# Feed-forward products that read and write their 512 columns in another order

## Chip, core and metric

The kernel runs on one core of one Trainium2 chip. The metric is the time of one execution on the device in microseconds (us); the median of three runs of the kernel before is 964.36 us (963.77 to 964.75).

## What is computed

Two blocks over 256 tokens of width 1024, in float32. The first block has two layers, each a mixer (layer 0 an mLSTM, layer 1 a windowed attention) and then a gated feed-forward network; the second block is a pair of causal attentions with a projection around them. The change touches only the feed-forward networks:

```
D_FF = 2816
def swiglu(h, w_in, w_out):
    gu = h @ w_in                                # 256 x 1024 @ 1024 x 5632
    gate, up = gu[..., :D_FF], gu[..., D_FF:]
    return (jax.nn.silu(gate) * up) @ w_out      # 256 x 2816 @ 2816 x 1024
for i in range(2):
    x = x + mixer(rmsnorm(x, norm_mix_w[i]))
    x = x + swiglu(rmsnorm(x, norm_ffn_w[i]), ffn_w_in[i], ffn_w_out[i])
```

## The kernel before

Every engine runs a program of its own, written out by hand, and waits for the others on semaphores. Each float32 operand is split into a high and a low part of type float32r (`w_hi`, `w_lo`, `x_hi`, `x_lo`, and so on): ScalarE writes the high part, VectorE the difference. A product is then three matmuls into the same PSUM bank, made by the helper `mm3` (its matmuls are lines L452, L453 and L454 of the profile): high times high, high times low, low times high. In each the first operand is stationary and is loaded into the array anew, and the second one moves through it.

The hidden width of the feed-forward is cut into 11 parts of 256, f = 0 to 10. Part f needs one chunk of `w_in` (1024 rows, 256 gate and 256 up columns, so 512 columns beside each other) and two units of `w_out` (128 rows of 1024 columns each). A chunk lies as 8 rows of 512 columns in one of the two slots of `w_hi` and `w_lo`, a unit as 1024 columns in a slot of `s_hi` and `s_lo`.

- `up(f)`: for each half of the tokens (r = 0, 1) and each of 8 k-tiles an `mm3` with 128 tokens of `x_hi`/`x_lo` stationary and the chunk's 512 columns moving, summed in the bank `acc[b_]`: 48 matmuls. Columns 0 to 255 of the bank are the gate, 256 to 511 the up part; ScalarE and VectorE read them afterwards (`ffn_nat`, L1414 and L2068).
- `turn(f - 1)`: four transposes of the previous part's result on TensorE (L732), in the middle of `up(f)` at r = 0 and k = 4; ScalarE and VectorE split the outcome into `ffh` and `ffl` (tiles `g_hi` and `g_lo` in the profile).
- `down(f)`: for two k-tiles, two token halves and two halves of the output's columns an `mm3` with `ffh`/`ffl` stationary and 512 columns of `s_hi`/`s_lo` moving, summed over all f in banks 4 to 7: 24 matmuls.

A step of the loop is thus `up(f)` and `down(f - 1)`, 72 matmuls of 512 columns and four transposes. f = 0 of the up products is made by `first`, and f = 10 of the down products by `last_down`. SyncE loads the next chunk and units as the slots of the raw weights come free.

A row of `x_hi` has 272 elements (1088 bytes), a row of `w_hi` 512 (2048 bytes). The output projection of a mixer, outside this change, runs the same three matmuls of 512 moving columns with `y_hi` and `y_lo` stationary (tiles `s_hi` and `s_lo` in the profile), whose rows are 256 elements (1024 bytes).

Of the kernel before, what the change touches and what calls it, by code (L numbers as in the profile page):

```python
# [26 lines left out]
P = 128  # L27
# [5 lines left out]
KT = D // P  # L33
CH = 512
# [130 lines left out]
def two_blocks(nc, w_main, w_side, params, rows, c_l0, c_l1, c_b2, ident_d, x_d, x_t, meta_d, pos_d, out_d):  # L165
    ctx = ExitStack()
    with ctx:
# [6 lines left out]
        bank = [ctx.enter_context(nc.psum_tensor(f"bank{i}", [P, 512], F32)) for i in range(8)]  # L174
        acc, tp = bank[0:2], bank[2:4]
# [7 lines left out]
        w_hi = sb("w_hi", [P, 2, KT, CH], F32R)  # L183
        w_lo = sb("w_lo", [P, 2, KT, CH], F32R)
        s_raw = sb("s_raw", [P, 2, D])
        s_hi = sb("s_hi", [P, 2, D], F32R)
        s_lo = sb("s_lo", [P, 2, D], F32R)
        h = sb("h", [P, R, D])
        x_hi = sb("x_hi", [P, KT, L], F32R)
        x_lo = sb("x_lo", [P, KT, L], F32R)  # L190
# [26 lines left out]
        ffh = g_hi[:, 0:512].rearrange("p (k t) -> p k t", k=2)  # L217
        ffl = g_lo[:, 0:512].rearrange("p (k t) -> p k t", k=2)
# [230 lines left out]
        def _(pe):  # L449
            def mm3(out, ah, al, bh, bl, first, last):  # L450

                pe.matmul(out, ah, bh, start=first, stop=False)  # L452
                pe.matmul(out, ah, bl, start=False, stop=False)  # L453
                return pe.matmul(out, al, bh, start=False, stop=last)  # L454
# [126 lines left out]
            for k in range(KT):  # L581
                ins = mm3(bank[5][:, 0:S], s_hi[:, 0, k * P:(k + 1) * P], s_lo[:, 0, k * P:(k + 1) * P],
                          x_hi[:, k, M:L], x_lo[:, k, M:L], k == 0, k == KT - 1)
            ins.then_inc(gates_ps, 1)
            for k0 in (0, KT // 2):
                for i in range(2):
                    for k in range(k0, k0 + KT // 2):
                        ins = halves_tile(C_MK, None, 2 * i, k, to=bank[6 + i])
# [8 lines left out]
            for c in range(2):  # L597
                for r in range(R):
                    part_a(C_MV + c, ("mv", c, r), r, 0, KT)
                    if c == 0:  # L600
# [5 lines left out]
                        for hh in range(H0):  # L606
                            ins = pe.transpose(bank[4][:, hh * P:(hh + 1) * P], mkT[:, hh, r * P:(r + 1) * P], ident[:, :])
# [4 lines left out]
            for d in range(2):  # L612
                for r in range(R):
                    a = (d * R + r) * H0
                    pe.transpose(bank[5][:, a:a + H0], row_c[0:H0, d, r * P:(r + 1) * P], ident[0:H0, 0:H0])
                    pe.transpose(bank[5][:, 16 + a:16 + a + H0], row_e[0:H0, d, r * P:(r + 1) * P], ident[0:H0, 0:H0])
            for d in range(2):
                ins = pe.transpose(bank[5][:, 32 + d * H0:32 + (d + 1) * H0], row_w[0:H0, d, :], ident[0:H0, 0:H0])
# [3 lines left out]
            for hh in range(H0):  # L622
# [14 lines left out]
                for r in range(R):  # L637
                    ins = pe.matmul(bank[4][:, r * P:(r + 1) * P], mkT[:, hh, r * P:(r + 1) * P],
                                    mqT[:, hh, r * P:(r + 1) * P], start=True, stop=True)
# [23 lines left out]
                for r in range(R):  # L663
                    for d in range(2):
# [9 lines left out]
                        ins = pe.matmul(b[:, 0:VW], m_sd[:, d, r, :], v_aug[:, r, hh, :], start=True, stop=not second)  # L674
                        if second:
                            pe.wait_ge(c_ok, 2 * hh + d + 1)
                            pe.wait_ge(qi_ok, hh + 1)
                            ins = pe.matmul(b[:, 0:VW], m_qi[:, d, :], m_c[:, d, :], start=False, stop=True)
# [27 lines left out]
            def ffn(layer, mixer, next_st):  # L706
                name, c0, u0 = f"ffn{layer}", C_FFN[layer], U_DOWN[layer]
                n0 = USE[(name, 0, 0)]

                def up(f, j, transposes):  # L710

                    slot = (c0 + j) % 2
                    for r in range(R):
                        b_ = (n0 + r) % 2
                        pe.wait_ge(acc_free[b_], (n0 + r) // 2 + f)
                        for k in range(KT):
                            if r == 0 and k % 4 == 0:
                                pe.wait_ge(w_lo_ok, 2 * (c0 + f) + k // 4 + 1)
                            if transposes and r == 0 and k == 4:
                                turn(f - 1)  # L720
                            cols = tok_cols(r)
                            ins = mm3(acc[b_][:, :], x_hi[:, k, cols], x_lo[:, k, cols],
                                      w_hi[:, slot, k, :], w_lo[:, slot, k, :], k == 0, k == KT - 1)
                        ins.then_inc(acc_ready[b_], 1)

                def turn(f):

                    for r in range(R):
                        pe.wait_ge(acc_free[(n0 + r) % 2], (n0 + r) // 2 + f + 1)
                    for ks in range(2):  # L730
                        for r in range(R):
                            ins = pe.transpose(bank[2][:, ks * S + r * P:ks * S + (r + 1) * P],  # L732
                                               ffn_nat[:, 1, r, ks * P:(ks + 1) * P], ident[:, :])
                    ins.then_inc(g_tp, 1)

                def down(f, parts=(0, 1), first=False):
                    pe.wait_ge(g_lo_ok, FB * layer + f + 1)
                    for ks in parts:
                        slot = (u0 + ks) % 2
                        pe.wait_ge(s_lo_ok, u0 + 2 * f + ks + 1)  # L740
                        for r in range(R):
                            for cc in range(2):
                                ins = mm3(bank[4 + 2 * r + cc][:, :], ffh[:, ks, r * P:(r + 1) * P],
                                          ffl[:, ks, r * P:(r + 1) * P], s_hi[:, slot, cc * CH:(cc + 1) * CH],
                                          s_lo[:, slot, cc * CH:(cc + 1) * CH], first and ks == 0, False)
                        ins.then_inc(s_used, 1)

                def last_down(f):

                    pe.wait_ge(g_lo_ok, FB * layer + f + 1)  # L750
                    for cc in range(2):
                        cols = slice(cc * CH, (cc + 1) * CH)
                        for ks in range(2):
                            pe.wait_ge(s_lo_ok, u0 + 2 * f + ks + 1)
                            if ks:
                                wh, wl = last_sh[:, 2 * cc:2 * cc + 2, :], last_sl[:, 2 * cc:2 * cc + 2, :]
                            else:
                                wh, wl = s_hi[:, u0 % 2, cols], s_lo[:, u0 % 2, cols]
                            for r in range(R):
                                if (cc, ks, r) == (1, 1, 1):  # L760
                                    pe.wait_ge(h_half, layer + 1)
                                    to_stationary(next_st, residual_rows, None, 0, ks=range(2))
                                ins = mm3(bank[4 + 2 * r + cc][:, :], last_gh[:, ks, r * P:(r + 1) * P],
                                          last_gl[:, ks, r * P:(r + 1) * P], wh, wl, False, ks == 1)
                        ins.then_inc(s_used, 1)


                def first(k, r):
                    if k % 4 == 0:
                        pe.wait_ge(w_lo_ok, 2 * c0 + k // 4 + 1)  # L770
                    cols = tok_cols(r)
                    ins = mm3(acc[(n0 + r) % 2][:, :], x_hi[:, k, cols], x_lo[:, k, cols],
                              w_hi[:, c0 % 2, k, :], w_lo[:, c0 % 2, k, :], k == 0, k == KT - 1)
                    if k == KT - 1:
                        ins.then_inc(acc_ready[(n0 + r) % 2], 1)

                pe.wait_ge(acc_free[n0 % 2], n0 // 2)
                for k in range(KT - 2):
                    st_wait(f"f{layer}", k)
                    if k == 2:  # L780
                        evacuated((mixer, 1, 0), (mixer, 1, 1))
                    to_stationary(f"f{layer}", residual_rows, None, 0, ks=(k + 2,))
                    for r in range(R):
                        if (k, r) == (0, 1):
                            pe.wait_ge(acc_free[(n0 + 1) % 2], (n0 + 1) // 2)
                        first(k, r)
                st_wait(f"f{layer}")
                for r in range(R):
                    for k in (KT - 2, KT - 1):
                        first(k, r)  # L790
                up(1, 1, True)
                down(0, first=True)
                up(2, 2, True)
                down(1)
                with pe.Fori(1, (FB - 1) // 2 - 1) as i:
                    up(2 * i + 1, 1, True)
                    down(2 * i)
                    up(2 * i + 2, 2, True)
                    down(2 * i + 1)
                up(FB - 2, 1, True)  # L800
                down(FB - 3)
                up(FB - 1, 2, True)
                down(FB - 2, (0,))
                turn(FB - 1)
                down(FB - 2, (1,))
                last_down(FB - 1)
# [24 lines left out]
            for r in range(R):  # L831
                ins = pe.transpose(bank[6][:, r * P:(r + 1) * P], stat[:, 24 + r:25 + r].to_broadcast([P, P]), ident[:, :])
# [81 lines left out]
            for k in range(KT):  # L914
                ins = pe.transpose(bank[6][:, k * M:(k + 1) * M], um[0:M, k * P:(k + 1) * P], ident[0:M, 0:M])
# [1751 lines left out]
```

## Time and profile before

| What | Value |
|---|---|
| Median of three runs | 964.36 us |
| Span of the profiled execution | 963.6 us |
| TensorE matmuls, busy | 939.2 us (97%) |
| TensorE weight loads, busy | 779.7 us (81%) |
| VectorE busy | 585.4 us (61%) |
| ScalarE busy | 479.5 us (50%) |
| DMA | 150.30 MB, mean 156 GB/s |

Busy time of TensorE counts a matmul to its modelled end, and matmuls overlap; how far they follow one another is read from their starts. The profile gives the span of the profiled execution as its only time; the median of the runs lies 0.8 us above it.

### The profile page before, as it was taken

What the parts mean: (1) busy time and instruction counts of PE and PEld (TensorE: products, weight loads), DVE (VectorE), ACT (ScalarE), POOL (GpSimd) and SP (SyncE); (2) the same over time, 40 slices, a digit from 0 to 9 for tenths busy, and PEclk for the clock granted to TensorE, in tenths of its full rate; (3) what the DMA queues carried; (4) which work ended last, traced back from release to release, by engine and by line L of the source; (5) the groups of instructions that cost most, each with busy time, mean ns of one, the idle gap of its engine ahead of it and who ended that gap; (6) DMA issues with size and microseconds to landing.
All of it is one profiled execution on the core that took longest, in us unless ns stands there. A gap on an engine that the chain in (4) does not pass through costs nothing.

```text
span 963.6 us, 13667 instructions
## 1 busy us (share of the span) xinstructions
PE 939.2 (97%) x5035; PEld 779.7 (81%) x5035; DVE 585.4 (61%) x1078; ACT 479.5 (50%) x770; POOL 24.7 (3%) x39
## 2 busy tenths in 40 slices
PE   6999899999999999999999999999999999999996
PEld 6877678888888899878888888889987878878775
DVE  5866857655454678566463644877665556565665
ACT  6565556353443548454443434685344454445442
POOL 0014200000000000000000000000000000000000
PEclk9999999999999999999999999999999999999999
DMA  8542345545546322246546364232423242533441
GB/s 301 211 178 85 103 179 218 209 184 190 201 154 236 134 88 89 88 171 244 194 163 229 131 243 154 85 131 99 165 93 127 88 162 101 175 130 130 166 166 44
DMA packets 25607, 150.30 MB, mean 156 GB/s; under 512 B 3024, under 2 KB 3152, under 8 KB 11344
## 3 DMA queue, kind: packets, MB, share of 16 engines
q1 hardware_dynamic: 24912, 147.44, 41.9%
q0 software_dynamic: 640, 2.11, 0.7%
q8 instruction: 36, 0.59, 0.2%
q14 instruction: 19, 0.16, 0.0%
HBM read 148.50 MB, written 1.05 MB: 155 GB/s over the span
## 4 chain that ended last, share of the span: by engine, by line
PE 84%; DVE 7%; ACT 3%; DMA 3%; DVEq 1%; issue 1%; SPq 0%; ACTq 0%
PE bank L452 24%; PE bank L453 24%; PE bank L454 23%; DMA w_raw<-w_main_dram 3%; DVE w_lo L1808 2%; PE bank L523 1%; PE bank L1009 1%; PE bank L732 1%; DVE arena L2195 1%; PE bank L1024 1%; PE bank L1062 1%; PE bank L870 1%; PE bank L1044 1%; PE bank L1045 1%; PE bank L846 1%
## 5 line engine op out<-in xcount | busy, mean ns | idle before, releaser
L452 PE MATMUL bank<-w_hi,x_hi 128*128 128x512 f32 (+2 forms) x648 | 262.6, 405 | 1.7 <-DVE x_lo L1747 0.9
L453 PE MATMUL bank<-w_lo,x_hi 128*128 128x512 f32 (+2 forms) x648 | 253.9, 392 | 0.0
L454 PE MATMUL bank<-w_hi,x_lo 128*128 128x512 f32 (+2 forms) x648 | 252.2, 389 | 0.0
L452 PEld LDWEIGHTS bank<-w_hi,x_hi 128*128 128x128 f32 x648 | 122.2, 189 | 33.3 <-issue 5.6
L1722 DVE TENSOR_TENSOR w_lo<-w_raw,w_hi 128x2048 fp32r<-128x2048 f32 x50 | 114.4, 2292 | 57.0 <-ACT w_hi L1212 56.5
L454 PEld LDWEIGHTS bank<-w_hi,x_lo 128*128 128x128 f32 x648 | 121.7, 188 | 27.2
L453 PEld LDWEIGHTS bank<-w_lo,x_hi 128*128 128x128 f32 x648 | 122.0, 188 | 22.3
L1212 ACT ACTIVATE w_hi<-w_raw 128x2048 fp32r<-128x2048 f32 x54 | 103.2, 1917 | 58.1 <-DMA w_raw<-w_main_dram 52.0
L1808 DVE TENSOR_TENSOR w_lo<-w_raw,w_hi 128x2048 fp32r<-128x2048 f32 x51 | 116.2, 2283 | 4.8 <-ACT w_hi L1273 4.7
L1273 ACT ACTIVATE w_hi<-w_raw 128x2048 fp32r<-128x2048 f32 x50 | 94.9, 1907 | 14.7 <-DMA w_raw<-w_main_dram 14.2
L452 PE MATMUL bank<-x_hi,w_hi 128*128 128x256 f32 (+1 forms) x272 | 80.4, 296 | 8.9 <-DVE w_lo L1818 8.6
L1414 ACT ACTIVATE ffn_nat<-bank,stat 128x256 f32<-128x256 f32 x44 | 20.9, 474 | 136.9 <-PE bank L454 136.9
L2068 DVE SCALAR_TENSOR_TENSOR ffn_nat<-bank,stat,ffn_nat 128x256 f32<-128x256 f32 x44 | 21.1, 482 | 104.2 <-ACT ffn_nat L1414 104.1
L454 PE MATMUL bank<-x_hi,w_lo 128*128 128x256 f32 (+1 forms) x272 | 77.8, 286 | 0.0
L453 PE MATMUL bank<-x_lo,w_hi 128*128 128x256 f32 (+1 forms) x272 | 77.8, 286 | 0.0
L1490 ACT ACTIVATE arena<-arena,small 128x144 f32<-128x144 f32 x64 | 29.5, 461 | 76.4 <-DVE small L2172 76.4
L452 PE MATMUL bank<-s_hi,g_hi 128*128 128x512 f32 x166 | 65.4, 394 | 0.5 <-ACT arena L1233 0.4
L454 PE MATMUL bank<-s_hi,g_lo 128*128 128x512 f32 x166 | 65.4, 394 | 0.0
L453 PE MATMUL bank<-s_lo,g_hi 128*128 128x512 f32 x166 | 65.3, 393 | 0.0
L452 PEld LDWEIGHTS bank<-x_hi,w_hi 128*128 128x128 f32 x272 | 52.5, 193 | 12.4 <-issue 11.5
L452 PE MATMUL bank<-w_hi,s_hi 128*128 128x512 f32 x128 | 53.1, 415 | 0.7 <-DVE h L1999 0.4
L453 PEld LDWEIGHTS bank<-x_lo,w_hi 128*128 128x128 f32 x272 | 52.6, 193 | 0.0
(357 smaller groups left out, 1452.4 us busy)
## 6 DMA issues: line engine op xcount, KB each, us to landing
w_raw<-w_main_dram SPq DMA_DIRECT2D x111, 1024.0 KB, 4.9
s_raw<-w_side_dram SPq DMA_DIRECT2D x51, 512.0 KB, 4.2
w_raw<-w_main_dram SPq DMA_DIRECT2D x2, 512.0 KB, 6.7
h<-x_dram SPq DMA_DIRECT2D x2, 512.0 KB, 10.9
arena<-rows_dram POOLq DMA_DIRECT2D x2, 512.0 KB, 4.1
arena<-x_t_dram SPq DMA_DIRECT2D x1, 768.0 KB, 7.3
out_dram<-arena SPq DMA_DIRECT2D x1, 512.0 KB, 2.6
out_dram<-arena SPq DMA_DIRECT2D x2, 256.0 KB, 2.1
```

Source lines behind the costliest of these rows:

```text
L452: pe.matmul(out, ah, bh, start=first, stop=False)
L453: pe.matmul(out, ah, bl, start=False, stop=False)
L454: return pe.matmul(out, al, bh, start=False, stop=last)
L523: ins = pe.transpose(b[:, M + r * P:M + (r + 1) * P], src(r, k), ident[:, :])
L732: ins = pe.transpose(bank[2][:, ks * S + r * P:ks * S + (r + 1) * P], ffn_nat[:, 1, r, ks * P:(ks + 1) * P], ident[:, :])
L1212: act.activation(w_hi[:, slot, 4 * g:4 * g + 4, :], w_raw[:, g, :, :], ACT.Copy).then_inc(w_hi_ok, 1)
L1273: act.activation(w_hi[:, slot, 4 * g:4 * g + 4, :], w_raw[:, g, :, :], ACT.Copy).then_inc(w_hi_ok, 1)
L1414: act.activation(ffn_nat[:, 0, r, :], acc[(n0 + r) % 2][:, 0:256], ACT.Silu, scale=stat[:, 24 + r:25 + r]).then_inc(silu_ok, 1)
L1490: ins = act.activation(tiles(r), tiles(r), ACT.Exp, bias=small[:, s0 + 2 + r:s0 + 3 + r], accum_out=small[:, s0 + 4 + r:s0 + 5 + r])
L1722: dve.tensor_tensor(w_lo[:, slot, 4 * g:4 * g + 4, :], w_raw[:, g, :, :], w_hi[:, slot, 4 * g:4 * g + 4, :], ALU.subtract).then_inc(w_lo_o ...
L1808: dve.tensor_tensor(w_lo[:, slot, 4 * g:4 * g + 4, :], w_raw[:, g, :, :], w_hi[:, slot, 4 * g:4 * g + 4, :], ALU.subtract).then_inc(w_lo_o ...
L2068: dve.scalar_tensor_tensor(out=ffn_nat[:, 1, r, :], in0=acc[b_][:, 256:512], scalar=root_col(r), in1=ffn_nat[:, 0, r, :], op0=ALU.mult, op ...
```

## The change

The moving operand and the output of the loop's matmuls are seen through the same rearranged access pattern, so that each column still goes to its own place, but the columns are read and written in another order. `lines` cuts the 512 columns into `a` equal blocks and takes four columns (16 bytes) of each block in turn: from two halves in layer 0 (columns 0-3, 256-259, 4-7, 260-263, ...), from four quarters in layer 1 (0-3, 128-131, 256-259, 384-387, 4-7, ...). `blocks` does this for the down products of layer 0 with eight columns (32 bytes) from two halves, and leaves layer 1 as it is. The stationary operands, the number and the order of the instructions on every engine, and their waits stay the same. `first` and `last_down` are not touched.

```
+                def lines(t):
+
+                    return t.rearrange("p (a g e) -> p g a e", a=4 if layer else 2, e=4)
+
+                def blocks(t):
+
+                    return t.rearrange("p (a g e) -> p g a e", a=2, e=8) if layer == 0 else t
+
                 def up(f, j, transposes):
...
                             cols = tok_cols(r)
-                            ins = mm3(acc[b_][:, :], x_hi[:, k, cols], x_lo[:, k, cols],
-                                      w_hi[:, slot, k, :], w_lo[:, slot, k, :], k == 0, k == KT - 1)
+                            ins = mm3(lines(acc[b_][:, :]), x_hi[:, k, cols], x_lo[:, k, cols],
+                                      lines(w_hi[:, slot, k, :]), lines(w_lo[:, slot, k, :]), k == 0, k == KT - 1)
...
                             for cc in range(2):
-                                ins = mm3(bank[4 + 2 * r + cc][:, :], ffh[:, ks, r * P:(r + 1) * P],
-                                          ffl[:, ks, r * P:(r + 1) * P], s_hi[:, slot, cc * CH:(cc + 1) * CH],
-                                          s_lo[:, slot, cc * CH:(cc + 1) * CH], first and ks == 0, False)
+                                ins = mm3(blocks(bank[4 + 2 * r + cc][:, :]), ffh[:, ks, r * P:(r + 1) * P],
+                                          ffl[:, ks, r * P:(r + 1) * P], blocks(s_hi[:, slot, cc * CH:(cc + 1) * CH]),
+                                          blocks(s_lo[:, slot, cc * CH:(cc + 1) * CH]), first and ks == 0, False)
```

## Rows read from the trace of the kernel before

**Rows 1.** The page: span, busy time and share of each engine, granted clock by slice.

```profile
span 963.6 us, 13667 instructions
...
PE 939.2 (97%) x5035; PEld 779.7 (81%) x5035; DVE 585.4 (61%) x1078; ACT 479.5 (50%) x770; POOL 24.7 (3%) x39
...
PEclk9999999999999999999999999999999999999999
```

**Rows 2.** The loop's step in two layers: start, length, matmuls of TensorE (timeline).

```profile
200.07 0.60 PE L732 MATMUL bank<-ident,ffn_nat 128*128 128x128 f32 x4
...
217.17 0.60 PE L732 MATMUL bank<-ident,ffn_nat 128*128 128x128 f32 x4
...
217.84 0.40 PE L453 MATMUL bank<-w_lo,x_hi 128*128 128x512 f32 x1
...
432.77 0.60 PE L732 MATMUL bank<-ident,ffn_nat 128*128 128x128 f32 x4
...
586.67 0.60 PE L732 MATMUL bank<-ident,ffn_nat 128*128 128x128 f32 x4
```

**Rows 3.** Two steps of the loop: stretch, length, busy us of each engine, clock, DMA.

```profile
149.00:166.10 17.10, 17.10 (x79) 13.92 (x78) 10.76 (x9) 9.96 (x9) 0.00 (x0) 1.00 0.71 262
200.30:217.40 17.10, 17.10 (x79) 13.92 (x78) 9.42 (x9) 7.59 (x8) 0.00 (x0) 1.00 0.49 184
```

**Rows 4.** Down products within one step: first of 24, and the matmul behind them.

```profile
208.85 0.39 PE L452 MATMUL bank<-s_hi,g_hi 128*128 128x512 f32 x1
...
214.39 0.39 PE L452 MATMUL bank<-w_hi,x_hi 128*128 128x512 f32 x1
```

**Rows 5.** Matmuls of 256 moving columns, ahead of 15 us and behind it (22 and 42 apart).

```profile
8.97 0.41 PE L453 MATMUL bank<-x_lo,w_hi 128*128 128x256 f32 x1
...
13.66 0.41 PE L454 MATMUL bank<-x_hi,w_lo 128*128 128x256 f32 x1
...
14.99 0.28 PE L452 MATMUL bank<-x_hi,w_hi 128*128 128x256 f32 x1
...
19.96 0.28 PE L452 MATMUL bank<-x_hi,w_hi 128*128 128x256 f32 x1
```

**Rows 6.** Mixer's output projection, 512 moving columns: two matmuls, 12 apart.

```profile
129.23 0.39 PE L454 MATMUL bank<-w_hi,s_lo 128*128 128x512 f32 x1
...
131.95 0.40 PE L454 MATMUL bank<-w_hi,s_lo 128*128 128x512 f32 x1
```

**Rows 7.** Weight loads of 48 columns and the matmuls of 512 behind them.

```profile
706.05 0.12 PEld L491 LDWEIGHTS bank<-w_lo,g_hi 128*48 128x48 f32 x1
...
706.05 0.39 PE L490 MATMUL bank<-w_hi,g_hi 128*48 128x512 f32 x1
...
707.65 0.40 PE L491 MATMUL bank<-w_lo,g_hi 128*48 128x512 f32 x1
```

**Rows 8.** The last down products: moving operand of two runs of 256, then contiguous.

```profile
318.87 0.40 PE L452 MATMUL bank<-x_hi 128*128 128x512 f32 x1
...
320.27 0.39 PE L452 MATMUL bank<-s_hi,x_hi 128*128 128x512 f32 x1
...
321.65 0.39 PE L452 MATMUL bank<-x_hi 128*128 128x512 f32 x1
```

**Rows 9.** Four plain float32 matmuls of 512 columns, and the start behind them.

```profile
728.88 1.98 PE L1062 MATMUL bank<-arena 128*128 128x512 f32 x4 [0.33 <-ACT arena L1658]
730.70 0.87 PE L1009 MATMUL bank<-arena 128*128 128x144 f32 x4
```

**Rows 10.** VectorE within the step: the parts that TensorE needs next.

```profile
198.75 2.29 DVE L1722 TENSOR_TENSOR w_lo<-w_raw,w_hi 128x2048 fp32r<-128x2048 f32 x1 [0.16 <-ACT w_hi L1212]
200.96 2.35 DVE L2089 TENSOR_TENSOR s_lo<-s_raw,s_hi 128x1024 fp32r<-128x1024 f32 x2
203.23 0.69 DVE L2073 TENSOR_TENSOR g_lo<-bank,g_hi 128x512 fp32r<-128x512 f32 x1
```

## The prediction

> **What bounds the kernel now.** I read the page first. Of a span of 963.6 us, TensorE's matmuls fill 939.2, VectorE 585.4 and ScalarE 479.5, and the granted clock stands at its full level in every slice [rows 1]. Then the timeline of the feed-forward loops. A step of the loop begins with the four transposes of L732; from one such start to the next, 200.07 to 217.17, are 17.10 us, and in layer 1 nine steps fill 432.77 to 586.67, which is 17.10 us again for each [rows 2]. In both stretches by engine TensorE is busy for 17.10 of 17.10 us. The DMA's share differs (0.71 and 0.49), VectorE's and ScalarE's work too, and the step stays as long [rows 3]. So TensorE alone sets the loop, and nothing that the other engines do beside it reaches it. The other engines are early by much: the low part of the hidden values (`g_lo`) is ready at 203.23 + 0.69 = 203.92 and the side weights at 203.31 [rows 10], and the down products that need them begin at 208.85 [rows 4]; the second half of the main chunk is ready at 201.04 [rows 10] and is first used at 214.39 [rows 4].
>
> What the reader is to see next is the distance between starts. The four transposes and the first matmul behind them take 217.84 - 217.17 = 0.67 us [rows 2]; the other 71 matmuls of 512 columns take 17.10 - 0.67 = 16.43 us, 231.4 ns each. The 24 down products among them take 214.39 - 208.85 = 5.54 us, 230.8 each [rows 4]; the 47 up products take the other 10.89 us, 231.7 each. 512 columns at 2.4 GHz are 213.3 ns. So each matmul takes 17.5 to 18.4 ns more than its columns.
>
> Where do these come from? At 1.2 GHz, before 15 us, 22 matmuls of 256 columns take 4.69 us, 213.2 ns each, just their columns; at 2.4 GHz 42 of them take 4.97 us, 118.3 ns against 106.7 for the columns [rows 5]. So the surplus appears only when float32r columns are read at the full rate. It is not the weight load's length: in a stretch where each load fetches 48 columns, seven matmuls take 1.60 us, 228.6 ns each [rows 7]. But it does depend on where the stationary operand lies: in the output projection of the mixer, with the same 512 moving columns, twelve matmuls take 2.72 us, 226.7 ns each [rows 6]. There the stationary tiles lie 1024 bytes apart, in the loop 1088 (`x_hi`). I take that as two parts: 226.7 - 213.3 = 13.4 ns that every such matmul has, and 5.0 ns (up) or 4.1 ns (down) that come and go with how the read of the moving operand and that of the next weights meet.
>
> **The change part by part.** No instruction, wait or transfer is added, removed or moved; each changed matmul still streams 512 columns. Counted from the loops: up in layer 0, 10 parts x 48 = 480 (lines of four from two halves); up in layer 1, 480 (from four quarters); down in layer 0, 10 x 24 = 240 (lines of eight from two halves). Down in layer 1 keeps its order. That makes 1200 matmuls. What counts is the new distance between starts for each of the three patterns, and no row shows any of them, so each is bounded.
>
> *From below (a gain).* The whole surplus could go: 960 x (231.7 - 213.3) + 240 x (230.8 - 213.3) = 17.7 + 4.2 = 21.9 us. If only the part that comes and goes does: 960 x 5.0 + 240 x 4.1 = 4.8 + 1.0 = 5.8 us.
>
> *From above (a loss).* The dearest way in which 512 columns are read in this trace is plain float32: four in 730.70 - 728.88 = 1.82 us, 455 ns each [rows 9]. At that price 1200 matmuls would lose 1200 x (455 - 231.5) = 268 us. The nearest row to a broken order is one break: in the last down products six matmuls whose moving operand is two runs of 256 take 1.40 us, 233.3 ns each, and the next six, contiguous, 1.38 us, 230.0 each [rows 8]. The difference of 3.3 ns is no larger than what two starts of the same kind differ by, so a single break costs between nothing and 3 ns. The new patterns have 127 breaks for each up product and 63 for each down product, 960 x 127 + 240 x 63 = 137,040 in all.
>
> *The value I take.* In the old order both reads walk forward through memory at different speeds, the moving one four columns in 1.67 ns, and where they meet depends on the address of each tile. In the new order the moving read stays near each address twice (halves) or four times (quarters) as long, with partners 1024 or 512 bytes off, and its walk slows from twice the pace of the weight load to the same pace or half of it. That should leave fewer meetings, so I take the part that comes and goes as saved and the constant part as kept: 226.7 ns, the lowest sustained distance that this trace shows for 512 float32r columns [rows 6]. The terms are 480 x 5.0 = 2.4 us in layer 0's up, 2.4 us in layer 1's up, 240 x 4.1 = 1.0 us in layer 0's down: 5.8 us.
>
> **How much of it reaches the end.** All of it: TensorE waits for nobody in the loop, and would not begin to. A step shorter by 72 x 5 ns = 0.35 us, or by 72 x 18 = 1.3 us with the whole surplus gone, stands against 4.9 us between `g_lo` and its use [rows 4, 10]. The loads follow the freeing of slots, which follows TensorE. ScalarE and VectorE read the banks in the old, contiguous order, as the output is rearranged with the input; their work is as before. So against the profiled execution: 963.6 - 5.8 = 957.8 us of span; the median of the runs is 0.8 above the span, so 958.6 us.
>
> **What the skill says.** The Trainium skill ("TensorE: Matmul & The Clock Gate", Back-to-back issue gap) puts the distance of matmuls at N / 2.4 + 2.5 ns, 215.8 for 512 columns; the rows above show 226.7 to 231.7, so here the measurement decides, and the page's value would mean an estimated gain of 1200 x 15.7 ns = 19 us if the new order reached it.
>
> **The rivals.**
> 1. *The whole surplus goes* (21.9 us, 942.5). For it: the surplus exists only at the full reading rate [rows 5], so it is in the delivery of the moving data, which is what changes. Against it: even where the address pattern is kindest, 13.4 ns stay [rows 6].
> 2. *Nothing changes* (964.4, within 2 us). The surplus may be a limit on bytes delivered: the same 2048 bytes per partition come through the same port, and whole lines of four stay together. For it: one break in the order shows no clear cost [rows 8], and loads of 48 columns left the surplus nearly as it was [rows 7], so meetings with the weights may weigh little.
> 3. *Each break costs, and the kernel is slower.* Place: the read of the moving operand, or the write into PSUM, which now jumps 1024 or 512 bytes after every 16. Price: one period of the 2.4 GHz clock, 0.417 ns, for each of 137,040 breaks is 57 us, 1021 us. It decides from a small price on: 5.8 us / 137,040 = 0.04 ns a break eats what I forecast. For it: every up product has 127 breaks, and one costs up to 3 ns by the rows. Against it: single breaks show no cost above scatter [rows 8]. Partly covered breaks, at a third of a period, would give 19 us, 983 us.
>
> The Trainium skill ("PSUM — Partial Sum Buffer", Specifications) says that any access to PSUM that is not contiguous slows matmuls significantly, and that speaks for rival 3. Another page of the Trainium skill ("Advanced Engine Details and Errata", Memory Cachelines) asks only for two accesses to a 16-byte SBUF line in a row and for pairs of neighbours in PSUM, both of which the new patterns keep; that speaks for rival 2. No row here has a PSUM output in short runs, so the trace settles neither.
>
> **How the numbers follow.** Forecast (the varying part saved, 952 to 962): 0.45. Rival 1: 0.12. Rival 2: 0.15. Rival 3: 0.28, of which about half above 984. What a measurement of this kernel tells from no change is about 0.2%, 1.9 us: faster 0.45 + 0.12 = 0.57, same 0.15, slower 0.28. The time is that of the likeliest case, 958.6 us, whose own range is 952 to 962. The range over the cases runs from 944 (most of rival 1) to 984 (the covered breaks of rival 3) and leaves out some 0.05 below and 0.14 above.
>
> **What would show it.** The distance between starts in the loop: 17.10 us a step before; 17.10 - 0.35 = 16.75 in layer 0, and 16.86 in layer 1, where only the 48 up products gain. Up products at 226 to 227 ns, spread less than before, prove the forecast; 216 rival 1; 231 rival 2; 250 and more rival 3, where the down products of layer 0 with half the breaks should lose half as much. The down products of layer 1 must stay at 230.8. I am wrong if the three patterns differ in sign, which my single mechanism doesn't allow, or if TensorE begins to wait in the loop.

## Result and profile after

The changed kernel takes 994.13 us (median; 993.99 to 994.27) against 964.07 us for the kernel before on the same chip: a ratio of 1.0312 with a 95% interval of 1.0298 to 1.0325, 30 us slower. I had forecast 958.6.

The page of the changed kernel, with the rows that answer to [rows 1]:

```profile
span 992.4 us, 13667 instructions
...
PE 968.5 (98%) x5035; PEld 782.4 (79%) x5035; DVE 586.0 (59%) x1078; ACT 479.7 (48%) x770; POOL 24.8 (2%) x39
...
PEclk9999999999999999999999999999999999999999
```

TensorE is busy for 29 us more, every other engine for as long as before, and the clock is the same. The timeline of one step of the loop in each layer of the changed kernel, which answers to [rows 2, 4]; in each layer the rows are the first transpose (L740), the up products at r = 1 from k = 4 on, the first of the 24 down products, the first up product behind them, and the next step's first transpose:

```profile
202.42 0.27 PE L740 MATMUL bank<-ident,ffn_nat 128*128 128x128 f32 x1
...
208.91 0.42 PE L452 MATMUL bank<-w_hi,x_hi 128*128 128x512 f32 x1
...
211.94 0.41 PE L452 MATMUL bank<-s_hi,g_hi 128*128 128x512 f32 x1
...
217.79 0.41 PE L452 MATMUL bank<-w_hi,x_hi 128*128 128x512 f32 x1
...
220.81 0.27 PE L740 MATMUL bank<-ident,ffn_nat 128*128 128x128 f32 x1
...
500.96 0.27 PE L740 MATMUL bank<-ident,ffn_nat 128*128 128x128 f32 x1
...
507.80 0.44 PE L452 MATMUL bank<-w_hi,x_hi 128*128 128x512 f32 x1
...
511.00 0.41 PE L452 MATMUL bank<-s_hi,g_hi 128*128 128x512 f32 x1
...
516.57 0.44 PE L452 MATMUL bank<-w_hi,x_hi 128*128 128x512 f32 x1
...
519.78 0.28 PE L740 MATMUL bank<-ident,ffn_nat 128*128 128x128 f32 x1
```

The step is 220.81 - 202.42 = 18.39 us in layer 0 and 519.78 - 500.96 = 18.82 in layer 1 (18.85 in the mean), where both were 17.10. The 24 down products take 217.79 - 211.94 = 5.85 us in layer 0, 243.8 ns each, and 5.57 us in layer 1, 232.1 each, where their order is the old one. The 12 up products from 208.91 to 211.94 take 252.5 ns each; from 507.80 to 511.00 they take 266.7. The means over the inner steps of the loop, per matmul, are:

| Matmuls | Read order | Before | After | Count | Cost, us |
|---|---|---|---|---|---|
| up, layer 0 | two halves by 4 | 231.7 | 252.4 | 480 | 9.9 |
| up, layer 1 | four quarters by 4 | 231.7 | 268.0 | 480 | 17.4 |
| down, layer 0 | two halves by 8 | 230.6 | 243.5 | 240 | 3.1 |

The sum is 30.4 us; the medians differ by 30.1. That is the whole loss: nothing waits in the loop, as a busy share of the step shows, here for two stretches of the changed kernel (stretch, length, busy us of PE, PEld, DVE, ACT, POOL, clock, DMA), which answer to [rows 3]:

```profile
200.00:218.40 18.40, 18.40 (x78) 14.05 (x77) 8.43 (x8) 7.25 (x8) 0.00 (x0) 1.00 0.47 172
501.00:519.80 18.80, 18.80 (x78) 14.10 (x77) 8.42 (x8) 7.21 (x7) 0.00 (x0) 1.00 0.44 167
```

### The profile page after: what moved, and what is told of

Read it like the earlier page. It is cut to its first block, busy times and chain, and to the rows that moved or that the text cites. A ratio compares the mean times of both kernels' runs of the same rounds, so it can differ in the third digit from the quotient of the medians.

```text
span 992.4 us, 13667 instructions
## 1 busy us (share of the span) xinstructions
PE 968.5 (98%) x5035; PEld 782.4 (79%) x5035; DVE 586.0 (59%) x1078; ACT 479.7 (48%) x770; POOL 24.8 (2%) x39
## 4 chain that ended last, share of the span: by engine, by line
PE 85%; DVE 7%; ACT 3%; DMA 2%; DVEq 1%; issue 1%; SPq 0%; ACTq 0%
PE bank L452 25%; PE bank L454 24%; PE bank L453 24%; DVE w_lo L1816 2%; DMA w_raw<-w_main_dram 2%; PE bank L523 1%; PE bank L1017 1%; PE bank L740 1%; DVE arena L2203 1%; PE bank L1032 1%; PE bank L1070 1%; PE bank L878 1%; PE bank L1053 1%; PE bank L1052 1%; PE bank L854 1%
## 5 line engine op out<-in xcount | busy, mean ns | idle before, releaser
L452 PE MATMUL bank<-w_hi,x_hi 128*128 128x512 f32 (+2 forms) x648 | 272.6, 421 | 1.8 <-DVE x_lo L1755 1.0
L454 PE MATMUL bank<-w_hi,x_lo 128*128 128x512 f32 (+2 forms) x648 | 263.7, 407 | 0.0
L453 PE MATMUL bank<-w_lo,x_hi 128*128 128x512 f32 (+2 forms) x648 | 262.8, 405 | 0.0
L453 PEld LDWEIGHTS bank<-w_lo,x_hi 128*128 128x128 f32 x648 | 123.1, 190 | 30.4
```

## Experiments

In the runs with groups, a figure is the mean distance between the starts of successive matmuls of a group (11 or 12 of them in a step), over the inner steps of the loop, in one profiled execution. Groups with the contiguous read and the stationary tile in its old place lie between 230.0 and 235.5 ns, so a difference of up to 5 ns between two groups is not yet one of their orders.

**1. Only the read, only the write.**

```
-  mm3(lines(acc[b_][:, :]), ..., lines(w_hi[:, slot, k, :]), ...)      # changed kernel
+  mm3(acc[b_][:, :], ..., lines(w_hi[:, slot, k, :]), ...)             # e1_read_only
+  mm3(lines(acc[b_][:, :]), ..., w_hi[:, slot, k, :], ...)             # e2_write_only
```

The down products of layer 0 are changed alike.

> The changed kernel with only the read of the moving operand in the new order; the output is written contiguously, so columns land in other places than they should (the result is scrambled, the work is the same). The changed kernel's distances between starts are about 251 and 256 ns (layer 0 up, two halves by four), 268 (layer 1 up, four quarters by four) and 243.5 (layer 0 down, two halves by eight), against 231 before. Theory R (the breaks cost in the read of the moving operand): all of this stays, 994 us. Theory W (they cost in the write into PSUM): 231 everywhere, 964 us. Theory B (each side has a share): between, and with the second run the two losses add up to 30 us.

> The changed kernel with only the output in PSUM in the new order; the moving operand is read contiguously, so columns land in other places (the result is scrambled, the work is the same). Theory R: 964 us, 231 ns between starts everywhere. Theory W: 994 us, with 251 to 268 ns. Theory B: between, and the losses of the two runs add up to 30 us.

Measured: only the read 994.33 us (ratio 1.0315, 1.0298 to 1.0332), only the write 964.08 us (0.9999, 0.9990 to 1.0009). The first transposes of two successive steps in layer 1, with only the read changed, and with only the write changed:

```profile
500.92 0.28 PE L740 MATMUL bank<-ident,ffn_nat 128*128 128x128 f32 x1
...
519.78 0.27 PE L740 MATMUL bank<-ident,ffn_nat 128*128 128x128 f32 x1
```

```profile
483.50 0.27 PE L740 MATMUL bank<-ident,ffn_nat 128*128 128x128 f32 x1
...
500.60 0.27 PE L740 MATMUL bank<-ident,ffn_nat 128*128 128x128 f32 x1
```

18.86 us against 17.10, the step of before. All of the loss is in the read of the moving operand; where the output goes in PSUM, in runs of 16 or 32 bytes, costs nothing. The Trainium skill ("PSUM — Partial Sum Buffer", Specifications) says that an access which is not contiguous slows matmuls significantly; here it does not. The next experiments therefore change the read alone.

**2. Is it the number of breaks?** Other patterns, one for each group of matmuls.

```
+  def lines(t, r):
+      a, e = ((2, 8), (2, 16), (4, 8), (4, 16))[2 * layer + r]
+  def blocks(t, cc):
+      a, e = ((4, 4), (2, 4), (8, 4), (2, 32))[2 * layer + cc]
```

> The changed kernel with other patterns, input and output alike, read by matmul group: layer 0 up, two halves by 8 columns (r = 0) and by 16 (r = 1); layer 1 up, four quarters by 8 (r = 0) and by 16 (r = 1); down products of layer 0, four quarters by 4 (first 512 columns) and two halves by 4 (second); of layer 1, eight parts by 4 (first) and two halves by 32 (second). Theory N (each break of the run has one price, about 0.17 to 0.2 ns): two halves by 8, 16, 32 give 243, 237, 234 and four quarters by 8 and 16 the same 243 and 237, eight parts by 4 some 253. Theory P (the number of parts counts too, as how often neighbours in order fall on the same place of the memory): four quarters cost more than two halves at the same run length, as 268 against 253 at four columns, some 250 at eight, and eight parts by 4 more than 275. In the down products a pattern costs what it costs in the up products.

Measured, in ns: two halves by 4, 8, 16, 32 columns: 253.4, 243.7, 240.1, 238.1. Four quarters by 4, 8, 16: 266.6, 232.3, 233.9. Eight parts by 4: 274.9. Both theories fail. Between two halves fewer breaks help, but even the 15 breaks of runs of 32 columns leave some 7 ns over the contiguous read; four quarters by 8 have the 63 breaks of two halves by 8 and cost nothing. The 233.9 for four quarters by 16 is the mean of 231.3 at k 0 to 3 and 236.5 at k 4 to 7. The 24 up products of layer 1 at r = 1, four quarters by 16, from the first row to the second:

```profile
498.90 0.40 PE L452 MATMUL bank<-w_hi,x_hi 128*128 128x512 f32 x1
...
504.52 0.44 PE L452 MATMUL bank<-s_hi,g_hi 128*128 128x512 f32 x1
```

5.62 us for 24, 234.2 ns each.

**3. Is it the load of the next weights, or the place of the stationary tile?** Three runs. In the first, with the old order of the read, the stationary tile of the up products stays the same (in layer 1 for four k at a time). In the second, the new order is read at k 0 to 3 of the up products alone and the output is contiguous, and at r = 0 only 32 of the 128 stationary columns are loaded. In the third, with the old order again, the stationary tile stays the same and begins at another place.

```
+  kx = k - k % 4 if layer else 0                                        # e4_same_stationary, x_hi[:, kx, cols]
+  cols = slice(tok_cols(r).start, tok_cols(r).start + (P if r else 32)) # e5_short_load
+  at = (32, 112)[r] if layer else (64, 128)[r]                          # e8b_stationary_place, x_hi[:, 0, at:at + P]
```

> The kernel before, with the old order, but the up products of the loop take their stationary tile from k-tile 0 of x for all eight k (layer 0), or from k-tile 0 for k = 0 to 3 and k-tile 4 for k = 4 to 7 (layer 1); the result is another, the work is the same. My prediction's reading (the part of the distance that comes and goes depends on where the stationary tile lies, 1088 bytes apart): both layers fall from 231.7 to 226.7 ns, 960 x 5 = 4.8 us, 959.5 us, and layer 1 does as layer 0, since rows 0 and 4 lie 4352 = 17 x 256 bytes apart. Rival (the distances vary for another reason, such as the moving operand's place): 231.7 ns and 964.3 us as before.

> The read in the new order only for k = 0 to 3 of the up products (two halves by 4 in layer 0, four quarters by 4 in layer 1), contiguous for k = 4 to 7, output contiguous; and at r = 0 only 32 of the 128 stationary columns are loaded and computed (the other rows of the bank keep old values; the result is another). Theory S (the new order's cost is the moving read's alone, its successive lines falling on the same part of the memory): at r = 0 as at r = 1, 252 and 268 ns, contiguous 231. Theory L (it comes from meetings of the moving read with the load of the next weights, which lasts a quarter as long here): at r = 0 the surplus over the contiguous order falls to about a quarter, 237 and 241 ns.

> The kernel before, old order, but the up products of the loop always take k-tile 0 of x as their stationary tile, from column 64 (r = 0) and 128 (r = 1) in layer 0 (multiples of 256 bytes from the tile's start; the earlier run with k-tile 0 had them 64 bytes past one), from column 32 and 112 in layer 1 (128 and 192 bytes past one); the result is another. Theory A (the place of the stationary tile relative to the moving one sets the distance, as the output projection's 226.7 ns, whose tiles begin at multiples of 512 bytes, suggests): layer 0 at 226.7 ns, layer 1 at some other steady values. Rival (it does not): 231 to 233 ns in all.

Measured. With the tile kept, at a place 64 bytes past a multiple of 256 (counted from the start of `x_hi`): 965.43 us (ratio 1.0011, 1.0002 to 1.0021), the up products at 232.6 to 233.3 ns; my reading had promised 226.7. With the tile at a multiple of 256 bytes: 226.7 ns at r = 1 (at r = 0 227.1 for k 0 to 3 and 229.8 for k 4 to 7); at 128 bytes past one 232.8; at 192 past one 229.0. So the place of the stationary tile does matter, by up to 6.6 ns at r = 1; its staying the same alone brought no gain. The kernel before shows the place too: there the single distances of the up products at r = 1 run from 224 to 237 ns and repeat every four k-tiles, and four rows of `x_hi` are 4352 bytes, 17 times 256. The 12 up products of layer 0, r = 1, k 4 to 7, with the tile 64 bytes past a multiple (first fence) and at a multiple (second):

```profile
205.68 0.39 PE L452 MATMUL bank<-w_hi,x_hi 128*128 128x512 f32 x1
...
208.48 0.39 PE L452 MATMUL bank<-s_hi,g_hi 128*128 128x512 f32 x1
```

```profile
203.71 0.39 PE L452 MATMUL bank<-w_hi,x_hi 128*128 128x512 f32 x1
...
206.43 0.39 PE L452 MATMUL bank<-s_hi,g_hi 128*128 128x512 f32 x1
```

2.80 us against 2.72. The short load, in turn, leaves the loss nearly as it was: two halves by 4 cost 248.5 ns with 32 stationary columns and 251.3 with 128; four quarters by 4, 267.5 and 267.0; contiguous, 231.3 and 231.9. The twelve products of two halves by 4 in layer 0, first with 128 stationary columns (203.92 to 206.93), then with 32 (215.26 to 218.25):

```profile
203.92 0.41 PE L452 MATMUL bank<-w_hi,x_hi 128*128 128x512 f32 x1
...
206.93 0.39 PE L452 MATMUL bank<-w_hi,x_hi 128*128 128x512 f32 x1
...
215.26 0.41 PE L452 MATMUL bank<-w_hi,x_hi 128*32 128x512 f32 x1
...
218.25 0.27 PE L737 MATMUL bank<-ident,ffn_nat 128*128 128x128 f32 x1
```

3.01 us against 2.99, where a loss that went with the number of columns loaded would have left about 2.84 (237 ns each). The load itself does not last a quarter as long, as the expectation has it: the trace shows 0.11 us in place of 0.19. By the 0.08 us that 96 columns fewer save, an estimate for the columns alone is 0.03 against 0.11. By either measure the loss should have shrunk, and it stayed. So the loss of the change does not come from meetings of the moving read with the load of the next weights.

**4. The distance between two streams, and single streams with a stride.** The moving read is made from a list of (step, count) pairs, one list for each group:

```
+  def walk(t, way):
+      return bass.AP(t.tensor, t.offset, [t.ap[0], *[list(d) for d in way]])
+  [(4, 64), (D, 2), (1, 4)]             # e6_distance: two streams of 4 columns, D columns apart
+  [(4, s), (4 * s, 128 // s), (1, 4)]   # e7_stride: every s-th line, s times over
```

> The kernel before with the moving operand of the loop's matmuls read as two interleaved streams of four columns whose distance differs by group (columns are partly read twice, so the result is another; every matmul still reads 512 columns and writes contiguously). Up, layer 0, k 0-3 and 4-7: 32 and 64 bytes (r = 0), 128 and 256 (r = 1); layer 1: 512 and 1024 (r = 0), 960 and 992 (r = 1). Down by k-tile: layer 0: 1008 and 272 bytes, layer 1: 16 and 528. Theory K (each break costs, wherever it leads): 252 ns for every distance. Theory M (the cost comes from both streams falling on the same part of an interleaved memory): 252 for multiples of the interleaving (1024 and down to some power of two), and 231 for those that are not, above all 1008, 992, 272, 528.

> The kernel before with one stream that takes each s-th line of 16 bytes and goes over the row s times, or with other patterns; output contiguous, so the result is another. Up, layer 0, k 0-3 and 4-7: s = 2 and 4 (r = 0), 8 and 16 (r = 1); layer 1: s = 32 and 64 (r = 0), two halves by 2 columns (8 bytes) and by 1 column (r = 1). Down: layer 0, every second pair of lines, and four quarters by 8; layer 1, eight parts by 8 and by 16. Theory K (each break costs): all strides alike, near 252 ns, the pairs near 243. Theory M (same part of an interleaved memory): little at s = 2, and more from the s on that is the interleaving, then 268 or more. Two accesses to each line (by 2) as good as four, by 1 column far slower if a line must be fetched for each column.

Measured, in ns:

| Distance of the streams, bytes | 16 | 32 | 64 | 128 | 256 | 272 | 512 | 528 | 960 | 992 | 1008 | 1024 |
|---|---|---|---|---|---|---|---|---|---|---|---|---|
| ns | 216.2 | 240.8 | 240.3 | 242.7 | 251.3 | 250.2 | 250.1 | 250.1 | 243.1 | 243.1 | 243.1 | 251.7 |

| Every s-th line of 16 bytes, s = | 2 | 4 | 8 | 16 | 32 | 64 |
|---|---|---|---|---|---|---|
| ns | 232.1 | 226.0 | 244.2 | 275.7 | 268.5 | 251.9 |

The other groups of the second run, in the down products: every second pair of lines 232.1, four quarters by 8 232.0, eight parts by 8 240.1, eight parts by 16 239.2.

Every second line has 127 breaks, as many as the changed up products, and costs nothing: a break as such has no price. Distances of a multiple of 256 bytes, or 16 more, cost 7 to 11 ns more than the others, and a walk in steps of 256 bytes is the dearest of these. That would fit a memory that is interleaved and repeats after 256 bytes, which is theory M, but only in part: 32 and 960 bytes cost some 10 ns over the contiguous read as well.

Two groups fell outside every theory, both below anything that I had seen for 512 columns. One is the distance of 16 bytes (columns 0-3, 4-7, 4-7, 8-11, 8-11, ...), here the 12 down products of one k-tile in layer 1:

```profile
505.31 0.38 PE L452 MATMUL bank<-s_hi,g_hi 128*128 128x512 f32 x1
...
507.91 0.41 PE L452 MATMUL bank<-s_hi,g_hi 128*128 128x512 f32 x1
```

2.60 us, 216.7 ns each, with the step to the next group. The other is the run of strides: two halves by one column (0, 256, 1, 257, ...), which I had expected to be the slowest of all, in up products at r = 1, k 4 to 7:

```profile
504.17 0.39 PE L452 MATMUL bank<-w_hi,x_hi 128*128 128x512 f32 x1
...
506.77 0.40 PE L452 MATMUL bank<-s_hi,g_hi 128*128 128x512 f32 x1
```

216.3 ns, while two halves by two columns take 331.9.

**5. Other reads by single columns.**

```
+  UP = [[(1, 2), (2, 256)], [(1, 4), (4, 128)], [(1, 16), (16, 32)], [(1, 64), (64, 8)],
+        [(1, 128), (128, 4)], [(8, 64), (1, 2), (2, 4)], [(4, 128), (1, 2), (2, 2)], [(8, 64), (4, 2), (1, 4)]]
+  DOWN = [[(1, 512)], [(1, 512)], [(1, 256), (256, 2)], [(2, 128), (256, 2), (1, 2)]]
```

> Other reads in single columns; output contiguous except where said, so the result is another. Up, layer 0, k 0-3 and 4-7: every 2nd and every 4th column (r = 0), every 16th and every 64th (r = 1); layer 1: four quarters by 1 column and, within each 8 columns, the four even ones and then the four odd ones (r = 0); within each 4 columns 0, 2, 1, 3, and a contiguous read written as three nested loops (r = 1). Down, layer 0: contiguous read in both k-tiles, the second with the PSUM output in pairs from two halves; layer 1: two halves by 1 column, and two halves by 2. Theory C (an innermost step other than one makes the read go column by column, which has no surplus whatever the step): 216 ns for all with single columns, 231 for the contiguous ones, 332 for two halves by 2. Theory D (it depends on how the columns spread over the interleaved memory): every 64th column (256 bytes) far slower than every 2nd. The output in pairs costs nothing by either.

Measured, in ns: every 2nd column 455.3, every 4th 461.1, every 16th 434.8, every 64th 504.0, four quarters by 1 278.9, evens and odds within 8 340.0, the order 0, 2, 1, 3 233.0, contiguous in nested loops 231.2, contiguous in the down products 235.5, two halves by 1 215.8, two halves by 2 335.4; the PSUM output in pairs from two halves 231.2, no cost. Single columns are thus no mode of their own, and theory C is wrong. Theory D fares little better: every 64th column is slower than every 2nd, but by a tenth, and every 16th is faster. The 12 up products with every 64th column, of layer 0:

```profile
246.51 0.73 PE L452 MATMUL bank<-w_hi,x_hi 128*128 128x512 f32 x1
...
252.55 0.44 PE L452 MATMUL bank<-s_hi,g_hi 128*128 128x512 f32 x1
```

6.04 us, 503 ns each: more than twice the contiguous read.

**6. A picture that fits them.** If two readers take the columns of the order in turn, what matters is how many columns in a row each takes from one line of 16 bytes. Two halves by 1: one reader walks 0, 1, 2, 3, the other 256, 257, 258, 259, four a line. Contiguous: 0, 2 and then 4, 6, two a line. Two halves by 2: 0, 256, 2, 258, one a line; four quarters by 1 (279 ns) likewise: 0, 256, 1, 257. Two streams 16 bytes apart: 4, 6, 4, 6 and then 8, 10, 8, 10, four a line. The Trainium skill ("Advanced Engine Details and Errata", Memory Cachelines) says that at least two accesses to a line are needed to absorb the memory's latency; in this picture the contiguous read has just these two, and no margin. I put it to patterns that it had not been made from:

```
+  UP = [[(8, 64), (1, 4), (4, 2)], [(2, 128), (256, 2), (0, 2)], [(16, 32), (1, 8), (8, 2)], [(1, 256), (0, 2)],
+        [(256, 2), (1, 128), (128, 2)], [(1, 256), (252, 2)], [(2, 128), (256, 2), (2, 2)], [(1, 512)]]
+  DOWN = [[(8, 64), (1, 4), (4, 2)], [(1, 512)], [(1, 256), (64, 2)], [(16, 32), (1, 8), (8, 2)]]
```

> A picture that fits all groups so far is put to new patterns: the moving columns are read by two readers in turn, one for the 1st, 3rd, 5th column of the order and one for the 2nd, 4th, 6th, and what counts is how many columns in a row each reader takes from one line of 16 bytes: four, no surplus (216 ns); two, near the limit (226 to 276 by where the lines lie); one, 280 to 500. Output contiguous, the result is another. Up, layer 0: 0, 4, 1, 5, 2, 6, 3, 7 within each 8 columns (k 0-3; four a line) and each column of the two halves twice, 0, 0, 256, 256, 2, 2 (k 4-7; one); 0, 8, 1, 9, ... within each 16 (r = 1, k 0-3; four) and 0, 0, 1, 1, 2, 2 (k 4-7; four). Layer 1: quarters paired by single columns, 0, 128, 1, 129 and then 256, 384 (k 0-3; four), 0, 252, 1, 253 (k 4-7; four); 0, 2, 256, 258, 2, 4 (r = 1, k 0-3; one) and contiguous (k 4-7; two). Down, layer 0: 0, 4, 1, 5 again (first k-tile) and contiguous; layer 1: 0, 64, 1, 65 and 0, 8, 1, 9 (four each). The picture expects 216 ns in the seven groups with four, 231 in the two contiguous ones and about 335 in the two with one. Rival (a jump to another place is what matters, and the two halves by 1 column were a special case of equal distance of 1024 bytes): the local patterns within 8 and 16 columns and the distances of 1008, 512 and 256 bytes differ from 216 and from each other, and each column twice is cheap wherever it stands.

Measured: all eight groups with four columns a line or more take 215.8 or 216.7 ns, the two contiguous ones 231.7 and 232.9, the two with one a line 327.9 and 333.3. (The expectation says seven groups; its list has eight.) From the first row to the second are the 12 up products of layer 0 whose order is 0, 8, 1, 9, ... within 16 columns:

```profile
205.26 0.39 PE L452 MATMUL bank<-w_hi,x_hi 128*128 128x512 f32 x1
...
207.86 0.38 PE L452 MATMUL bank<-w_hi,x_hi 128*128 128x512 f32 x1
```

2.60 us, 216.7 ns each. The picture foretold every group, and the rival none of the local patterns. Two of the twelve groups are contiguous reads, known before, so ten tested it. It stays a picture: another account that counts the same columns per line would pass the same test.

**7. A kernel that is faster than both.** The weights lie in memory with the even columns in the first half of 512 and the odd ones in the second, and the read takes one from each half in turn, so the order of the output is the natural one.

```
+  EVEN_ODD = np.concatenate([np.arange(0, CH, 2), np.arange(1, CH, 2)])   # layout of the weights' columns
+  def evens_odds(t):
+      return t.rearrange("p (a g) -> p g a", a=2) if len(t.shape) == 2 else t.rearrange("p a g -> p g a")
-  w_hi[:, slot, k, :], w_lo[:, slot, k, :]
+  evens_odds(w_hi[:, slot, k, :]), evens_odds(w_lo[:, slot, k, :])        # and in down, first, last_down
```

> The kernel before, all 1584 feed-forward matmuls of 512 columns read their moving operand one column from each half in turn (0, 256, 1, 257, ...), written contiguously; the weights are laid out in memory with the even columns in the first half and the odd ones in the second, so that the result is the reference's. If single columns are read at the full rate in every group, as in the one group of the stride run (216.3 ns against 231.6): 1584 x 15.3 = 24 us less, 940 us, a step of the loop 16.0 us. Rival (that group read differently for its place in the loop, or other engines begin to bound the loop): 950 to 964 us.

> As the run of the feed-forward in single columns, and also every other product with 512 columns of main weights moving (the projections and the output projections of both blocks, some 1180 more matmuls); the result is the reference's. If each gains 15 ns: 18 us more, about 922 us. Rival (the stages with attention are bound elsewhere in part): 925 to 940 us.

Measured: the feed-forward alone 955.54 us (ratio 0.9916, 0.9900 to 0.9932); with the other products 944.03 us (0.9796, 0.9777 to 0.9815). Both are faster than the kernel before (964.19 us on the same chip) by more than the noise, and both miss what I had expected: 940 and 922 us. The first lies in the range of its rival, 950 to 964; the second is above even its rival's 925 to 940. A step of layer 0 of the first of them, down to the next step:

```profile
194.87 0.27 PE L736 MATMUL bank<-ident,ffn_nat 128*128 128x128 f32 x1
...
203.08 0.38 PE L452 MATMUL bank<-s_hi,g_hi 128*128 128x512 f32 x1
...
208.25 0.38 PE L452 MATMUL bank<-w_hi,x_hi 128*128 128x512 f32 x1
...
210.84 0.27 PE L736 MATMUL bank<-ident,ffn_nat 128*128 128x128 f32 x1
```

15.97 us, and every matmul in it at 215.8 ns, except behind the transposes. But not every step is so short; over nine steps the mean is 16.19 in layer 0 and 16.48 in layer 1. What TensorE and ScalarE wait for in that kernel (us in total, times, longest), the last row for the stretch 430 to 600 us:

```profile
PE bank L452 <- DVE g_lo L2077: 5.5, 6, 1.4
PE bank L527 <- DVE h L2113: 4.4, 2, 2.2
...
ACT w_hi L1216 <- DMA w_raw<-w_main_dram: 60.9, 19, 8.4
```

In the kernel before, TensorE never waits for `g_lo` and waits 0.4 us for `h`, and ScalarE waits 12.0 us for that transfer in the same stretch. The weights now arrive late; their split stands ahead of that of `g_hi` and `g_lo` on ScalarE and VectorE, and the 5 us by which `g_lo` was early are used up. The 4.4 us are the same thing behind the last down products of each layer: the sum into `h`, which the next transposes need, stands on VectorE behind the split of the next weights (in layer 0 that split ends at 313.77 us, and TensorE idles until 315.02). The profiled execution is the fastest of six; its span is 11.7 us shorter than before (951.9 against 963.6), where 24.2 were forecast, and the two waits are 9.9 of the missing 12.5 us. Between the medians 15.6 us are missing; no trace shows one of the slower executions. The single runs of these two kernels also scatter more than before, 953.7 to 959.3 and 939.8 to 948.0 us.

## Why the prediction was wrong

- *TensorE alone sets the loop; all of a change in its pace reaches the end.* Right: between the first and the last step of the loops, ten steps each, the changed kernel takes 12.5 and 17.1 us more, and the medians differ by 30.1. The slack of the other engines was right in size and is used up only in the kernel of experiment 7.
- *The surplus is in the delivery of the moving data at the full rate.* Right: experiment 1 shows that the loss is in that read alone, and experiments 4 to 7 that another order of it takes nearly the whole surplus away.
- *The value I take: fewer meetings with the weight load, 226.7 ns.* This is the step that failed, in sign: where it had 5.0 and 4.1 ns less for each matmul, the runs showed 20.7, 36.3 and 12.9 more. I argued from how the two reads walk through memory, but loading a quarter of the columns changes next to nothing in the loss, and the walk I called kinder (successive lines 1024 or 512 bytes apart) is one of the dear ones. What I had read from the 5 ns between two places in the program holds in part: with the stationary tile at a multiple of 256 bytes the loop's own products run at 226.7 ns. But that is a matter of where the stationary tile lies, and I applied it to an order of the moving read that no row showed.
- *13.4 ns that every such matmul has.* Wrong: with four columns a line for each reader, 215.8 ns are left, 2.5 more than the columns. The Trainium skill's 215.8 for 512 columns ("TensorE: Matmul & The Clock Gate", Back-to-back issue gap) is met there exactly, and my estimate of 15.7 ns a matmul for reaching it, set aside because rows showed 226.7, was the gain of the better order in experiment 7; how much of it reached the end is another matter, 8.6 us of 24.2.
- *Rival 1 and rival 2.* Neither came. But all but 2.5 ns of the surplus can be had, by another order.
- *Rival 3: each break costs.* It gave the sign, and its place was half right (the read, not PSUM). Its prices were 57 us, or 19 with the breaks partly covered, for a measured 30, and its mechanism is refuted: 127 breaks to every second line cost nothing. It had 0.28 and should have had more: the page of the Trainium skill that wants two accesses to each line was read by me as satisfied (and its subsection on PSUM repeats the warning against access that is not contiguous, which I left out), and I had no row for any read in short pieces.
- *Down products of layer 1 stay.* Right, 231.7 against 230.6 ns. That layer 0's down would lose half of what the up products lose: it was 12.9 against 20.7 ns in the same layer and 36.3 in layer 1, so the count of breaks does not give it.
- *The dearest read is plain float32, 455 ns.* Not so: every 64th column takes 504 ns. The 455 also took in the 0.53 us behind the first of the four matmuls; the other starts in that row are 429 ns apart.

What stays open: among reads with two columns a line, the distance runs from 226.0 to 276 ns. Repetition after 256 bytes fits which distances are dear among their neighbours, but not why two halves by 8 take 243.5 and four quarters by 8 232.3, nor how the place of the stationary tile shifts it by 6.6 ns. The two readers themselves are a picture that foretold ten new groups out of ten; no row shows them.

## What to carry to other kernels

Where float32r matmuls of 512 columns follow one another at 227 to 236 ns, as here, try the order in which the moving operand is read: in this kernel it was a lever in both directions. With single columns of two places interleaved (0, 256, 1, 257 or, within eight, 0, 4, 1, 5), and the data laid out for it, they ran at 216 ns; with whole lines interleaved most orders ran slower, up to 275 ns. Single columns as such are no recipe: four quarters by one column took 279 ns. When TensorE gains, look again at what stands in one queue with the data that it needs next.

## What the runs showed of the hardware

- Order of the PSUM output in runs of 8, 16 or 32 bytes: no cost (231.2 ns; 964.08 us against 964.41).
- Reading every 2nd to 64th column of a row of float32r takes 435 to 504 ns for 512 columns, as long as plain float32 or longer (starts 429 ns apart, 455 with the first [rows 9]); but two interleaved streams of single columns take 216, and four take 279.
- Every fourth line of 16 bytes (226.0 ns) is faster than the contiguous read (231.6).
- The place of the stationary tile, modulo 256 bytes, moves the distance between 226.7 and 233.3 ns; the length of its load (32 or 128 columns) moves it by less than 1 ns with the contiguous read.
